# GpSimd's gathers behind the next tile's low part, in a kernel of two transformer blocks

**Trace summary.** One profiled execution on the slowest core, in us unless ns is written; L12 is line 12 of the kernel. 1 busy time (PEld: TensorE's weight loads), 2 busy tenths in 40 slices (PEclk: granted clock), 3 DMA queues, 4 the chain that ended last, 5 costly groups with the idle time before them and its releaser, 6 DMA issues. The chain is left out here.

```text
span 3009.9 us, 43563 instructions
## 1 busy us (share of the span) xinstructions
PE 2847.2 (95%) x16102; PEld 2533.2 (84%) x16102; DVE 1992.6 (66%) x3325; ACT 1005.0 (33%) x1493; POOL 612.5 (20%) x433
## 2 busy tenths in 40 slices
PE   5999899999999999999998999999999988899998
PEld 5777678799787899999998999999997865688876
DVE  4788755334534568989967768888887345568843
ACT  2222244223333234343443333333334223422222
POOL 1333200000000047555654222222220000000000
PEclk9999999999999999999999999999999988999999
DMA  2111122111222247788989999999994200222232
GB/s 85 43 42 42 56 88 94 69 48 51 84 98 98 70 139 266 221 284 281 296 272 318 380 321 348 345 348 346 347 348 162 69 1 15 84 91 98 97 91 72
DMA packets 272280, 497.43 MB, mean 165 GB/s; under 512 B 121346, under 2 KB 176770, under 8 KB 271379
## 3 DMA queue, kind: packets, MB, share of 16 engines
q1 hardware_dynamic: 216850, 336.25, 33.4%
q0 software_dynamic: 36864, 134.23, 12.2%
q10 hardware_dynamic: 18432, 25.17, 2.3%
HBM read 443.15 MB, written 52.43 MB: 165 GB/s over the span
## 5 line engine op out<-in xcount | busy, mean ns | idle before, releaser
L253 PE MATMUL banks<-experts_third,experts_high 128*128 128x384 f32 x1024 | 342.1, 334 | 1.2 <-DVE experts_third L1940 1.2
L254 PE MATMUL banks<-experts_third,experts_high 128*128 128x384 f32 x1024 | 342.0, 334 | 0.0
L255 PE MATMUL banks<-experts_third,experts_low 128*128 128x384 f32 x1024 | 342.0, 334 | 0.0
L1754 POOL TENSOR_TENSOR experts_low<-experts_raw,experts_high 128x1024 fp32r<-128x1024 f32 x64 | 153.9, 2404 | 498.5 <-ACT experts_high L1660 498.3
L253 PE MATMUL banks<-hb_high,experts_high 128*128 128x384 f32 x688 | 241.0, 350 | 13.3 <-POOL experts_low L1754 8.9
L1717 ACT ACTIVATE experts_high<-experts_raw 128x1024 fp32r<-128x1024 f32 x128 | 135.8, 1061 | 338.9 <-PE banks L255 338.9
L254 PE MATMUL banks<-hb_low,experts_high 128*128 128x384 f32 x688 | 234.6, 341 | 0.0
L255 PE MATMUL banks<-hb_high,experts_low 128*128 128x384 f32 x688 | 234.4, 341 | 0.0
L1937 DVE TENSOR_TENSOR experts_low<-experts_raw,experts_high 128x1024 fp32r<-128x1024 f32 x128 | 156.8, 1225 | 101.9 <-issue 60.9
L253 PEld LDWEIGHTS banks<-experts_third,experts_high 128*128 128x128 f32 x1024 | 192.2, 188 | 1.5 <-DVE experts_low L1937 1.5
L254 PEld LDWEIGHTS banks<-experts_third,experts_high 128*128 128x128 f32 x1024 | 192.2, 188 | 0.0
(11 more groups left out here) (563 smaller groups left out, 7780.0 us busy)
## 6 DMA issues: line engine op xcount, KB each, us to landing
experts_raw<-in_u SPq DMA_DIRECT2D x128, 512.0 KB
experts_raw<-in_v SPq DMA_DIRECT2D x128, 512.0 KB
early_experts<-experts_A ACTq DMA_DIRECT2D x128, 192.0 KB
expert_weights<-shared SPq DMA_DIRECT2D x48, 512.0 KB
shared<-expert_weights SPq DMA_DIRECT2D x128, 192.0 KB
shared<-early_experts SPq DMA_DIRECT2D x128, 192.0 KB
ff_raw<-in_w_up SPq DMA_DIRECT2D x44, 512.0 KB, 3.2
ssd_raw_w<-in_w_xbc SPq DMA_DIRECT2D x26, 512.0 KB, 3.2
```

The costliest lines, as they stand in the source:

```text
L253: nc.tensor.matmul(to, w[0], x[0], start=start, stop=False)
L254: nc.tensor.matmul(to, w[0], x[1], start=False, stop=False)
L255: return nc.tensor.matmul(to, w[1], x[0], start=False, stop=stop)
L1754: nc.gpsimd.tensor_tensor(u_places[t % 3][1], raw[:, t % RING, :], u_places[t % 3][0].bitcast(F32), ALU.subtract).then_inc(u_low, 1)
```

**Old kernel.**

- median of 3 runs: 3012.4 us (3007.16 to 3012.54)
- the profiled execution: 3011.69 us, span 3009.9 us
- TensorE busy over the span: 2847.2 us (95%)
- DVE, ScalarE, GpSimd busy: 1992.6 (66%), 1005.0 (33%), 612.5 us (20%)
- mean granted TensorE clock: 0.975
- from 1120 to 1250 us: TensorE 121.32, DVE 116.95, GpSimd 80.45 us busy
- from 1250 to 1400 us: TensorE 142.92, DVE 136.60, GpSimd 89.06 us busy

**Computes.**

```python
def block(hb):                       # PEER_HEADS 8, PEER_N_KEYS 128, PEER_TOPK 16
    q = (hb @ w_q).reshape(n, PEER_HEADS, 2, PEER_HALF)
    s = jnp.einsum('nhid,hikd->nhik', q, sub_keys)
    s_top, i_top = lax.top_k(s, PEER_TOPK)
    ...
    w = jax.nn.softmax(best, axis=-1)
    u = jnp.take(u_tab, idx, axis=0)
    act = jax.nn.gelu(jnp.einsum('nhkd,nd->nhk', u, hb))
    out = jnp.einsum('nhk,nhkd->nd', w * act, jnp.take(v_tab, idx, axis=0))
```

**Modification.** In the loop over U tiles GpSimd issues, after the low part of tile t, the gathers set at tile t - 1 in place of those set at tile t. At t = TAIL, where GpSimd makes no low part any more, it issues both; from there on the order is the old one. Nothing else is touched.

```diff
                         nc.gpsimd.tensor_tensor(u_places[t % 3][1], raw[:, t % RING, :], u_places[t % 3][0].bitcast(F32),
                                                 ALU.subtract).then_inc(u_low, 1)
-                    for g in gathers_after(t):
+                    now = gathers_after(t - 1) if t < TAIL else gathers_after(t)
+                    if t == TAIL:
+                        now = gathers_after(t - 1) + now
+                    for g in now:
                         if g == 0:
                             pool.wait_ge(row_index, 3)
                         gather(g)
```

**Outcome.** Slower: a run takes 0.51% more time than it did.

The changed kernel took 3024.4 us (median of 6 runs, 3017.74 to 3029.81) against 3006.15 us before: a ratio of 1.0051, 95% interval [1.0033, 1.0068]. It is slower by 0.5%, some 15 us (the two medians alone differ by 18 us, 0.6%, inside that interval). The forecast was 3011 us, no change; the kernel before was then known at 3012.4 us.

A forecast was written before the change was run, and what follows sets the result against it. TensorE was taken as busy nearly without a break in the U stage, DVE close behind. Swallowed gain 0, stores -2, clock +1 gave about -1 us: 3011 us predicted, range 3004 to 3018.

The forecast's parts named there:

- The lead of the gathers: U stage: gathers issued one tile later, 4 to 9 us; nearly all lead by 19 us or more, so DVE should not starve.
- The first gathers wait for the row index either way: First gathers of the U stage: they wait for the row index with or without the change, so DVE should not starve.
- DVE's program is unchanged: Before DVE's last routing step, ending at 1214.53 us: no idle time, so TensorE coming 5.9 us earlier stands 5.9 us longer.
- The wait that was to go: TensorE's 5.87 us wait until 1205.07 us for a low part behind two blocked gathers: it goes, at most 5.9 us on offer.
- the gain was swallowed: Where TensorE turns the chosen keys, one tile later: nearly all of the 5.9 us is lost waiting for DVE, net 0.
- The clock fell: TensorE's pause at the turn: perhaps 1 to 2 us worse if it lies ahead of the spread work and the clock falls.
- Fewer gathers ahead of the stores: Stores to expert_weights: fewer gathers in front may shorten ScalarE's 8.5 us of waits by some 2 us.
- The named way to the other side: Later gathers miss dots or crowd weight loads, DVE runs late into several spread stretches: about 3020 us; slower had chance 0.13.

**Why the prediction was wrong.**

Here a low part is GpSimd's subtraction for one tile of U (L1754), gather g fetches the rows of DVE's dot product g, the turn is where TensorE transposes the keys that DVE's routing chose for a block of tokens (L1591), and a tile or stretch is late by its time from ScalarE's GELU of tile 0 on, against the same in the kernel before.

**The main cause.** The change made DVE late at places where TensorE waits for DVE: TensorE's waits at the three turns were 9.5 us in place of 2.6 us. It did so in two ways. Gathers came one tile later, and some had no tile to give: DVE waited 17.2 us for rows in place of 1.1 us. And GpSimd's low parts, displaced against DVE's routing, held its short steps: 14 of them in each of three blocks took 24.1 us in place of 20.9 us.

The profile of the changed kernel shows where each of the two cost time. The turn of block 1 came 4.1 us late: up to there DVE had waited 4.8 us more for rows, and its own busy time was 0.6 us less. Tiles 69 to 81 lost 4.0 us: DVE waited for no rows there and was busy 75.3 us in place of 72.2 us, and nearly all of the difference lies in held steps of block 3 (9.0 us in place of 5.9 us). Tiles 81 to 93 lost 2.9 us: DVE waited 5.7 us for rows, and 3.8 us less for TensorE. Of the 12.7 us by the last tile 2.0 us came later, and between tiles 33 and 69 nothing was lost.

With only the gathers set at tiles 67 to 85 moved, the kernel lost 0.19% [0.05, 0.33]; with only the three set at tile 16, 0.21% [0.05, 0.37]; with all but these two groups, 0.28% [0.12, 0.44]. So the loss of 0.51% has no single seat. For the stretch that varies least, the profiles show that it is lost only where gathers are moved: tiles 69 to 93 cost 6.8 us in the changed kernel, 6.5 and 7.9 us in two others that move the gathers there, 5.8 us with these alone, and nothing (under 0.1 us) in the three that leave them. The same split holds for DVE: in the four with these gathers moved it was busy 75.3 to 75.7 us over tiles 69 to 81 and waited 4.6 to 7.0 us for rows over tiles 81 to 93, in the others (the kernel before among them) 72.1 to 72.3 us and not at all.

**The lead of the gathers was mis-sized; this is the step that failed.** The prediction held that nearly all gathers lead their dots by 19 us or more, so that a tile of delay, 4 to 9 us, would not starve DVE. In the kernel before, the leads from issue to dot are 5.65 us for gather 0, 8.43 us for gather 24, 11.61 us for 38, and 11.62 and 11.50 us for 73 and 74 (from the starts of the two instructions). These are the five whose dots waited in the changed kernel: 5.86, 4.13, 1.39, 4.47 and 1.26 us. (Gather 1, 9.5 us, slips together with gather 0.) From issue to dot these five then took 6.5 to 8.8 us, so a lead of 11.6 us had less than one tile of the spread work (8.56 us) to give. Of the 85 moved gathers 17 had a lead under 19 us, and counted from tile 0 the 85 were issued 3.6 to 21.7 us later (the lag of the stage included), 60 of them by more than the 9 us that were allowed for. Looking at the many hid the few that matter. Not each wait reached the end: the 4.13 us of dot 24 were absorbed, since DVE then waited 4.2 us less for TensorE at tile 42 (0.47 in place of 4.71 us).

**"The first gathers wait for the row index either way" was wrong.** In the kernel before they waited for a low part as well, and the change put one more tile's low part ahead of them. In the changed kernel the index was ready at 1138.55 us, and the first gather was issued at 1145.07, behind two low parts. DVE's step that makes the index, and GpSimd:

```profile
1138.32 0.23 DVE L1902 CAST experts_row_i<-experts_row_f 128x128 uint32<-128x128 f32 x1
```

```profile
1138.92 2.41 POOL L1754 TENSOR_TENSOR experts_low<-experts_raw,experts_high 128x1024 fp32r<-128x1024 f32 x1 [0.92 <-ACT experts_high L1660]
1142.49 2.41 POOL L1754 TENSOR_TENSOR experts_third<-experts_raw,experts_third 128x1024 fp32r<-128x1024 f32 x1 [1.16 <-ACT experts_third L1660]
1145.07 1.16 POOL L1738 DMA_INDIRECT rows_ring<-in_u_rows,experts_row_i  x1 [0.17 <-issue]
```

That is 6.5 us behind the index; before it was 3.0 us (1143.32 to 1146.27). DVE's last step of block 1 began 4.2 us later than before, each counted from tile 0 (140.80 against 136.65 us).

**"DVE's program is unchanged" does not mean that its time is.** This was the second step to fail: the prediction put the effect on DVE's own steps at nothing. DVE's steps of the routing's third block in the changed kernel, and the low parts of GpSimd beside them:

```profile
1474.53 3.30 DVE L1840 TENSOR_TENSOR experts_picked<-experts_best 128x128 f32<-128x128 f32 x1
...
1480.15 2.27 DVE L1856 TENSOR_TENSOR experts_parts<-experts_parts,experts_pos 128x128 uint32<-128x128 uint32 x1
```

```profile
1470.68 0.96 POOL L1738 DMA_INDIRECT shared<-in_u_rows,experts_row_i  x1 [0.16 <-PE banks L255]
1471.95 0.94 POOL L1738 DMA_INDIRECT shared<-in_u_rows,experts_row_i  x1 [0.30 <-issue]
1472.90 2.42 POOL L1754 TENSOR_TENSOR experts_third<-experts_raw,experts_third 128x1024 fp32r<-128x1024 f32 x1
1475.26 2.42 POOL L1754 TENSOR_TENSOR experts_low<-experts_raw,experts_high 128x1024 fp32r<-128x1024 f32 x1
1479.78 2.48 POOL L1754 TENSOR_TENSOR experts_low<-experts_raw,experts_high 128x1024 fp32r<-128x1024 f32 x1 [2.11 <-ACT experts_high L1660]
```

The same two steps before:

```profile
1475.42 0.81 DVE L1837 TENSOR_TENSOR experts_picked<-experts_best 128x128 f32<-128x128 f32 x1
...
1478.55 0.29 DVE L1853 TENSOR_TENSOR experts_parts<-experts_parts,experts_pos 128x128 uint32<-128x128 uint32 x1
```

Each held step ends as a low part ends (1477.83 and 1477.68; 1482.42 and 1482.26). The 0.81 us of before was held as well, but only for the rest of a low part (1473.67 to 1476.08): how long a step is held depends on how much of the low part is left. The Trainium skill, "SBUF — State Buffer", section "SBUF: two separate sides", says that GpSimd and DVE share a pair of ports as an exclusive lock, held for the whole instruction, when DVE's operation reads two inputs from SBUF beside a GpSimd operation that reads it, or runs in a two-port mode. The trace agrees for the step with two inputs: 0.29 us alone, 2.27 us beside a low part of 2.48 us. The rows also show why the low parts lie there: two more gathers stand ahead of them, in the first fast tiles (4.16 us) behind the spread work (8.56 us a tile). The low part of 1472.90 began 1.63 us ahead of the first of the two steps; before, it began at 1470.12, 5.30 us ahead. The next loads of U followed late as well, so that ScalarE waited 3.38 us for one.

**The wait that was to go did not go.** The prediction took away 5.87 us of TensorE's wait for GpSimd. TensorE waited 5.86 us one tile later. A gather that waits for a slot blocks the low part behind it, whichever tile that belongs to; the new order only gave one more tile of 4.16 us ahead of the blockade. What the prediction said next held: the gain was swallowed at the turn, where TensorE stood 4.76 us in place of 0.30 us.

**The clock fell more than in the kernel before; what that cost is not shown.** It was forecast at 1 to 2 us. TensorE's two pauses, for the low part and at the turn of block 1, lie close together, and its granted clock fell behind them; it fell again behind the pause of 3.79 us at the turn of block 3. Windows of the changed kernel (start and end; us; busy us of TensorE, its weight loads, DVE, ScalarE and GpSimd, with the count of instructions; granted clock; busy share of the DMA engines; GB/s):

```profile
1215.00:1220.00 5.00, 5.00 (x24) 5.00 (x23) 4.78 (x6) 0.73 (x2) 0.00 (x0) 0.63 0.66 239
1500.00:1505.00 5.00, 1.52 (x6) 1.52 (x7) 4.85 (x10) 1.24 (x2) 4.14 (x3) 0.70 1.07 382
1505.00:1510.00 5.00, 5.00 (x24) 5.00 (x23) 4.36 (x6) 0.49 (x1) 0.00 (x0) 0.62 0.95 380
```

and of the kernel before:

```profile
1215.00:1220.00 5.00, 4.02 (x27) 3.70 (x26) 4.93 (x8) 0.96 (x3) 3.87 (x3) 1.00 0.97 344
1500.00:1505.00 5.00, 3.16 (x18) 2.85 (x18) 4.96 (x7) 0.88 (x2) 1.94 (x2) 1.00 1.04 419
1505.00:1510.00 5.00, 4.68 (x35) 4.68 (x36) 4.93 (x6) 1.20 (x2) 0.00 (x0) 1.00 0.64 255
```

A share of 0.62 is a stretch mostly at 1.2 GHz, 1.00 one at 2.4 GHz. The first matmul of the tile behind the turn at 1503.48 took 0.67 us, those ahead of the pause 0.34 us. From 1200 to 1225 us the mean granted clock was 0.73, in the kernel before 0.86; from 1495 to 1520 us it was 0.86 against 1.00. Yet the lag hardly grew behind the turns: from 4.1 us at the turn of block 1 to 4.6 us at tile 33, and from 7.1 us at that of block 3 to 7.8 us at tile 81. No run kept the clock up through the pause, so its share of the lag is not isolated.

**Fewer gathers ahead of the stores** (those of the weights, expert_weights) were to save some 2 us of ScalarE's 8.5 us of waits for them. These waits were 13.5 us in the changed kernel.

**The named way to the other side** (later gathers miss their dots, DVE late into several spread stretches, about 3020 us) is in the main what happened, though only five dots were missed. It was given as the strongest way to a slower kernel, and that had a chance of 0.13, with the leads read wrong.

**What stays open.** At tile 94 ScalarE, DVE and TensorE stand still within some 7 us, in the kernel before too, where the trace names only each other as what they waited for; in the changed kernel it names nothing on the core. ScalarE's gap there is 3.5 to 4.2 us in the four kernels that leave the gathers set at 93 to 95 where they were, the kernel before among them, and longer in the four that move them: 4.91 us in the changed kernel, 6.28 us where those at 16 and at 67 to 85 stayed, and 6.98 and 6.99 us in the other two. The DMA engines were full (a busy share of 1.02 from 1595 to 1600 us before). What the three wait for was not tried. How the loss splits between late rows, held DVE steps and late loads of U (ScalarE waited 99.1 us for them in place of 42.3 us) was read from the profiles above and not isolated: the runs moved gathers, which changes all three at once, and no run kept the gathers late with the low parts in their old place.

**What to carry to other kernels.**

When a transfer is moved behind other work, list the lead of every single transfer, from issue to first use, and compare the smallest ones with the delay; the average says nothing. An operation that can block on a slot holds everything behind it in its engine's order, so putting one item ahead of it moves the stall by one item and does not remove it. Where the engine that sets the end shares something with the engine that is reordered, its time is not fixed by its own program: look at how long its short steps take in the trace before calling a stretch unchanged, and at what the other engine does beside them.

**What was not expected of the hardware.**

A DVE step that waits for GpSimd can be held through two GpSimd instructions in a row. With only the gathers set from tile 30 on moved, a 128x128 product took 4.76 us beside two low parts that followed each other without a gap (4.70 us for the pair); with a gather's issue between them, in the kernel before, the same step took 2.43 us, and the same instruction on the first block 0.29 us. Separate low parts let DVE in; adjacent ones did not. The 3.30 us step of the changed kernel is the same, held over the seam of two adjacent low parts, and so are steps of 3.29 to 3.31 us in the three other kernels that moved the gathers set at 67 to 85. Dot products and other instructions of DVE that met such a seam were not held.
